# Spatial products of a gated branch interleaved with the first gate step, and squares summed on the vector engine

## The chip, the cores and the metric

The kernel runs on one core of a Trainium2 chip. The metric is the device time of one execution in microseconds. A core has a matmul engine (PE, TensorE) with its own weight-load path, a vector engine (DVE), a scalar engine (ACT), a general engine (POOL, GpSimd) and a queue engine (SP) that here issues nearly all transfers. The engines run their own instruction streams in order and meet only at semaphores.

## The reference, cut to what matters

One layer of a hybrid decoder on T = 288 tokens (256 of a prompt, 32 of eight sequences of four), width 2048. One input projection feeds three gated branches; the third one is touched here:

```
v, u = columns of (modulated h) @ w_in            # 1024 each, 8 heads of 128
vn   = rmsnorm(v, g_v)                            # needs sum over 1024 of v*v, per token
s    = einsum('hts,bnshc->bnthc', tril(w_s), vn) + b_s   # per head: 128 x 128 over the chunk's tokens
y_c  = u * s
branches = y_a @ w_br[0], y_b @ w_br[1], y_c @ w_br[2]
merged   = sum_n sigmoid(gate_n) * branches_n     # gate_n = (modulated h) @ three more 2048x2048 blocks
x = x + gt1 * (merged @ w_o)                      # then a 16-expert MoE of gated MLPs
```

The modulation comes from `c @ w_ada + b_ada`, of which most columns are needed only late and are computed in small pieces ("ada chunks") beside other work.

## The kernel before

All activations lie transposed, [128 features, tile, 288 tokens]. A float32 product is made of three fast ones (high x high, high x low, low x high): ACT writes the rounded head of a weight half (`split_hi`, 8 tiles of 128x128, to `wh`), DVE the rest (`split_lo`, to `wl`), PE runs `half`: 8 times three matmuls of 288 columns (lines 1357 to 1359). Three buffers of `wh`/`wl` rotate, so ACT may write half u+3 only when PE has used half u, and DVE's `split_lo` follows ACT's `split_hi`. A `tile` is two halves, one output tile of 128 features.

Stages, in the order of PE's stream:
- Ada chunks and first projection tiles (0 to 120 us of the trace), then `mix_tile` over 48 projection tiles in eight rounds of six (to 414 us).
- In the last round, between its tiles, the third branch is prepared. After tile s=0: the pool matmuls (line 1398). ACT then squares v into `vsq` (line 734). After tile s=1: `sums(vsq, WT, 7, WT)` multiplies ones into the eight squared tiles and so adds them over features (line 1294, 8 float32 matmuls, 16 records in the trace); DVE waits for `sums_done`, makes the reciprocal root (`rsqrt`) and scales v (line 957). On DVE this stands behind the `split_lo` of halves 2s+3 and 2s+4. After tiles s=3, 4, 5: `vtr`, six groups of transposes of v to token-major (line 1384), copied out by ACT (line 720) and DVE (line 963) in turns.
- Then, by itself, the spatial loop: for each of 8 heads, two 128x128x128 products and one 32-row product for the short sequences (lines 1419, 1420; float32, so 4+2 records), into bank 4+h%4. DVE adds the bias and multiplies by u (`yc_ready`), and POOL splits the result into head and rest for the matmuls to come (lines 590, 592). PE waits for `vtok_a`, `vtok_d` before the first head and for `yc_ready` 8 behind the last one.
- Sixteen gate steps (`gates_step`): three gate tiles from `hh`, `hl`; two ada chunks behind tile 0 and two behind tile 2; then three `branch` halves, with `ada_select` behind the second. Sigmoids on ACT, the weighted sum on DVE. The banks 6 and 7 that heads 2, 3, 6 and 7 use are also those of the ada chunks (6) and of `ada_select` (7).
- The output projection (`wo_tile`), the routing, and the MoE (about 1090 to 1565 us), then the final norm.

The transfers of the gate steps come from one SP stream: `ada_load(ot, j)` (1 MB) into one of only two buffers, allowed when the chunk that used it is done (`ada_used`); `gate_load` (1 MB each), `br_load` (1.5 MB). The order is: wait for `mix_mm` 8 (all heads done, because one ada buffer lies over `wst`), ada 0 and 1 of step 0, then per step: ada 2, ada 3, the three gate loads of the next step, ada 0 and 1 of the next step, its branch load. SP waits in this order; whatever stands behind a waiting load waits too.

Of the kernel before, what the change touches and what calls it, by code (L numbers as in the profile page):

```python
# [25 lines left out]
ALU = mybir.AluOpType  # L26
ACT = mybir.ActivationFunctionType
AX_X = mybir.AxisListType.X
# [3 lines left out]
KT = D // P  # L32
# [3 lines left out]
T = TP + TS  # L36
# [3 lines left out]
WT = W // P  # L40
# [17 lines left out]
SQ_BEFORE = 5  # L58
# [4 lines left out]
MIX_TILES = 48  # L63
MIX_RING = 6
# [42 lines left out]
def build(nc, x_in, c_in, conv_in, pool_in, par_in, inv_in, w_ada, w_mix, w_gt, w_br, w_o, pool_w, w_s, b_s,  # L107
          w_r, b_r, w_gate, w_up, w_down, y_out, conv_out, pool_out, v_out):
    ctx = ExitStack()
    with ctx:  # L110
# [11 lines left out]
        def region(off, end, *parts):  # L122
# [41 lines left out]
        vsq, = region(o_x, o_x + 12 * KB, ("vsq", [P, WT, T], F32))  # L164
# [26 lines left out]
        wr, mod, par, ident, ones, tri, iota, sel, w4, br, valid, lg, mk, cb, rk, sc, rnd = region(o_p, o_end, *lasting)  # L191
# [6 lines left out]
        a1, a2, v_var, v_rs, v_t = region(  # L198
            o_q2, o_end, ("a1", [P, KT, NSEQ], F32), ("a2", [P, KT, NSEQ], F32), ("v_var", [P, T], F32),
            ("v_rs", [P, T], F32), ("v_t", [P, T], F32))  # L200
# [27 lines left out]
        bank = [ctx.enter_context(nc.psum_tensor(f"bank{k}", [P, 512], F32)) for k in range(8)]  # L228

        def sem(name):  # L230
            return ctx.enter_context(nc.semaphore(name))
# [18 lines left out]
        sums_done, pool_mm, vtr_done, mix_mm = (sem(n) for n in ("sums_done", "pool_mm", "vtr_done", "mix_mm"))  # L250
# [4 lines left out]
        sq_ready, std_ready, part_ready, hh_ready, hi_ready = (  # L255
            sem(n) for n in ("sq_ready", "std_ready", "part_ready", "hh_ready", "hi_ready"))
        hp_ready = sem("hp_ready")
        tile_saved = sem("tile_saved")
        yb_ready, vtok_a, sig_ready, mh_ready, thi_ready, exp_ready, lgp_ready = (
            sem(n) for n in ("yb_ready", "vtok_a", "sig_ready", "mh_ready", "thi_ready", "exp_ready", "lgp_ready"))  # L260
# [8 lines left out]
            sem(n) for n in ("exp_in", "mk_ready", "rounds_ready", "oh_ready", "gc_ready", "xg_d", "hid_ready",  # L269
                             "ylo_ready", "acc_ready", "round_ready", "y_ready"))  # L270
        ya4_ready = sem("ya4_ready")
        wcol_done, wcol_ready, y_done = (sem(n) for n in ("wcol_done", "wcol_ready", "y_done"))
        shift_sums, shifts_spread, shift_logits = (sem(n) for n in ("shift_sums", "shifts_spread", "shift_logits"))
        u_ready, u15_ready, u15s_ready, seq_done, seq_ready = (
# [591 lines left out]
        def _(dve):  # L866
# [81 lines left out]
            for s in range(MIX_RING):  # L948
                for k in (2 * s + 3, 2 * s + 4):
                    split_lo(mix_then_gates(MIX_IT - 1, k))  # L950
                if s == 1:

                    dve.wait_ge(sums_done, 2)
                    rsqrt(bank[7][:, 0:T], W, 2)
                    for f in range(WT):
                        v = proj[:, 4 * WT + f, :]
                        dve.scalar_tensor_tensor(v, v, par[:, C_GV + f:C_GV + f + 1], v_rs[:], ALU.mult, ALU.mult)\
                            .then_inc(vn_ready, 1)
                if s >= 3:
                    u = 2 * (s - 3) + 1  # L960
                    n = TT[u // 2][1]
                    dve.wait_ge(vtr_done, u + 1)
                    dve.tensor_copy(vtok[0:n, u // 2, 512:1024], bank[7][0:n, :]).then_inc(vtok_d, 1)

            for h in range(WT):
                dve.wait_ge(mix_mm, h + 1)
                b = bank[4 + h % 4]
                u = proj[:, 5 * WT + h, :]
                tt(b[:, 0:TP].rearrange("p (n t) -> p n t", n=2), b[:, 0:TP].rearrange("p (n t) -> p n t", n=2),
                   bs[:, h, :].unsqueeze(1).broadcast_to([P, 2, P]), ALU.add)  # L970
                chain.link(tt(smp(b[:, TP:T]), smp(b[:, TP:T]), bs[:, h, 0:NL].unsqueeze(1).broadcast_to([P, NB, NL]),
                              ALU.add))
                tt(u, b[:, 0:T], u, ALU.mult).then_inc(yc_ready, 1)
# [4 lines left out]
                tt(ml[:, f0:f1, :], merged[:, f0:f1, :], mh[:, f0:f1, :].bitcast(F32), ALU.subtract).then_inc(ml_ready, 1)  # L978

            def gates_step(ot, unit):
                split_lo(unit(ot, 3))
                for k in range(4, 10):
                    if k == 9 and unit is gates_then_wo:
                        for part_ in range(len(MERGED_PARTS) - 1):
                            merged_rests(part_)
                    split_lo(unit(ot, k))
                br0 = ot * GATE_HALVES + (MIX_HALVES + 6 + NSPL)
                dst = merged[:, ds(ot, 1), :].rearrange("p a t -> p (a t)")
                dve.wait_ge(sig_ready, ot * 3 + (3 + 3))  # L990
                dve.wait_ge(w_used, br0 + 1)
                tt(gt[:, 0, :], bank[3][:, 0:T], sig[:, 0, :], ALU.mult)
                split_lo(unit(ot, 10))
                dve.wait_ge(w_used, br0 + 2)
                chain.link(tt(gt[:, 1, :], bank[4][:, 0:T], sig[:, 1, :], ALU.mult))
                chain.link(tt(dst, gt[:, 0, :], gt[:, 1, :], ALU.add))
                if unit is not gates_then_wo:
                    split_lo(unit(ot, 11))
                save_mod(ot + ADA1_BLOCKS, ot * 4 + 2 * KT)
                dve.wait_ge(w_used, br0 + 3)  # L1000
                chain.link(tt(gt[:, 0, :], bank[5][:, 0:T], sig[:, 2, :], ALU.mult))
                tt(dst, dst, gt[:, 0, :], ALU.add).then_inc(merged_ready, 1)

            with dve.Fori(0, KT - 1) as ot:
                chain.loop(ot, 3)
                gates_step(ot, gate_unit)
            chain.end(KT - 1)
            gates_step(KT - 1, gates_then_wo)
# [273 lines left out]
        def _(pe):  # L1282
# [5 lines left out]
            def sums(src, n, b, q_of):  # L1288

                for f in range(n):  # L1290
                    if f % q_of == 0:
                        sums.quarter += 1
                        pe.wait_ge(sq_ready, sums.quarter)
                    last = mm(bank[b][:, 0:T], ones[:], src[:, f, :], start=f == 0, stop=f == n - 1)
                last.then_inc(sums_done, 1)
# [92 lines left out]
            for s in range(MIX_RING):  # L1388
                mix_tile(MIX_IT - 1, s)
                if s == 0:  # L1390
                    pe.wait_ge(masked, 1)
                    for f in range(WT):
                        g = f // 2
                        pe.wait_ge(d_ready, 2 * g + 2)
                        if f >= 2:
                            pe.wait_ge(yb_ready, f - 1)
                        for k in range(2):
                            last = mm(bank[6 + f % 2][:, 0:T], pw[:, g, k, f % 2, :], proj[:, 4 * (2 * g + k) + 3, :],
                                      start=k == 0, stop=k == 1)
                        last.then_inc(pool_mm, 1)  # L1400
                if s == 1:
                    pe.wait_ge(yb_ready, WT)
                    sums(vsq, WT, 7, WT)
                if s == 3:
                    pe.wait_ge(vn_ready, WT)
                if s >= 3:
                    vtr(2 * (s - 3))
                    vtr(2 * (s - 3) + 1)

            pe.wait_ge(vtok_a, 3)  # L1410
            pe.wait_ge(vtok_d, 3)
            for h in range(WT):
                b = bank[4 + h % 4]
                if h >= 4:
                    pe.wait_ge(yc_ready, h - 3)
                elif h < 2:
                    pe.wait_ge(tile_saved, MIX_RING + MIX_TILES)
                for c in range(2):
                    mm(b[:, P * c:P * c + P], vtok[:, c, P * h:P * h + P], wst[:, h, :], start=True, stop=True)
                mm(b[:, TP:T], vtok[0:TS, 2, P * h:P * h + P], bd[:, h, :], start=True, stop=True).then_inc(mix_mm, 1)  # L1420
# [5 lines left out]
                          (ysp[:, 4 * WT:5 * WT, :], ysp[:, 5 * WT:6 * WT, :])][n]  # L1426
                half(gate_unit(ot, 6 + n), 3 + n, hi, lo, 0, True, True)

            def gates_step(ot):
                for n in range(3):  # L1430
                    pe.wait_ge(sig_ready, ot * 3 + (n + 1))
                    tile(gate_unit, ot, 2 * n, n, hh, hl)
                    if n == 0:
                        pe.wait_ge(part_ready, ot + ADA1_BLOCKS + 1)
                        for j in range(2):
                            ada_chunk(adaw[j], j, ada_loaded[j], ot * 32 + 16)
                for j in range(2, 4):
                    ada_chunk(adaw[j % 2], j, ada_loaded[j % 2], ot * 32 + 32)
                pe.wait_ge(merged_ready, ot + 1)
                for n in range(3):  # L1440
                    branch(ot, n)
                    if n == 1:
                        ada_select(ot + ADA1_BLOCKS)

            pe.wait_ge(yc_ready, WT)
            with pe.Fori(0, KT) as ot:
                gates_step(ot)

            for q in range(4):
# [336 lines left out]
```

## Time and profile before

| | us |
|---|---|
| median of 3 runs (1588.86 to 1597.56) | 1595.71 |
| the profiled execution | 1596.44 |
| its span, first to last instruction | 1594.7 |
| PE busy | 1523.0 (96%) |
| DVE / ACT / POOL busy | 583.6 / 472.7 / 250.3 |
| mean granted TensorE clock | 0.984 |
| HBM traffic | 286 GB/s over the span |

### The profile page before, as it was taken

All of it is one profiled execution on the core that took longest, in us unless ns stands there. A gap on an engine that the chain in (4) does not pass through costs nothing.

```text
span 1594.7 us, 26577 instructions
## 1 busy us (share of the span) xinstructions
PE 1523.0 (96%) x10373; PEld 1186.2 (74%) x10373; DVE 583.6 (37%) x979; ACT 472.7 (30%) x598; POOL 250.3 (16%) x421
## 2 busy tenths in 40 slices
PE   5889999999999999999999999999999999999995
PEld 2569999999889899898998999996445445345443
DVE  2334444434433334333334335544122222222225
ACT  2223333334244334444334433333101101101103
POOL 0005998601400000000000002443000000000001
PEclk9899999999799999999999999999999999999997
DMA  9997555442267675676665677427999999999992
GB/s 375 415 392 252 169 173 178 162 161 80 93 266 290 262 290 234 235 290 277 275 264 224 269 292 303 169 79 311 377 421 421 420 421 422 422 422 422 421 422 83
DMA packets 65535, 456.71 MB, mean 286 GB/s; under 512 B 7712, under 2 KB 8096, under 8 KB 12624
## 3 DMA queue, kind: packets, MB, share of 16 engines
q1 hardware_dynamic: 64768, 454.66, 71.8%
q0 software_dynamic: 720, 1.41, 0.3%
q8 instruction: 30, 0.49, 0.1%
q14 instruction: 17, 0.14, 0.0%
HBM read 452.93 MB, written 3.12 MB: 286 GB/s over the span
## 4 chain that ended last, share of the span: by engine, by line
PE 83%; DMA 13%; DVE 2%; issue 1%; ACT 1%; SPq 0%; DVEq 0%; ACTq 0%; PEldq 0%
PE bank L1357 18%; PE bank L1359 17%; PE bank L1358 17%; PE bank L1590 10%; PE bank L1629 5%; DMA ada<-in_w_ada 5%; DMA dring<-in_w_down 5%; PE bank L1303 4%; DMA ring<-in_w_up 3%; PE bank L1557 2%; PE bank L1571 1%; PE bank L1572 1%; PE bank L1312 1%; PE bank L1608 1%; DMA x<-in_x 1%
## 5 line engine op out<-in xcount | busy, mean ns | idle before, releaser
L874 DVE TENSOR_TENSOR wl<-mixw,wh 128x1024 fp32r<-128x1024 f32 x212 | 272.7, 1287 | 438.4 <-ACT wh L666 431.8
L1357 PE MATMUL bank<-hh,wh 128*128 128x288 f32 x1440 | 429.6, 298 | 1.4 <-DVE proj L874 1.4
L1358 PE MATMUL bank<-hl,wh 128*128 128x288 f32 x1440 | 425.8, 296 | 0.0
L1359 PE MATMUL bank<-hh,wl 128*128 128x288 f32 x1440 | 424.3, 295 | 0.0
L666 ACT ACTIVATE wh<-mixw 128x1024 fp32r<-128x1024 f32 x212 | 224.4, 1059 | 332.6 <-PE bank L1359 326.3
L1357 PEld LDWEIGHTS bank<-hh,wh 128*128 128x128 f32 x1440 | 270.8, 188 | 15.0 <-issue 14.9
L1359 PEld LDWEIGHTS bank<-hh,wl 128*128 128x128 f32 x1440 | 272.1, 189 | 0.0
L1358 PEld LDWEIGHTS bank<-hl,wh 128*128 128x128 f32 x1440 | 271.4, 188 | 0.1
L1590 PE MATMUL bank<-ring,xg 128*64 128x512 f32 x512 | 231.8, 597 | 4.8 <-DMA ring<-in_w_up 3.0
L1592 PE MATMUL bank<-ring,xg 128*64 128x512 f32 x512 | 232.1, 598 | 0.0
L1590 PEld LDWEIGHTS bank<-ring,xg 128*64 128x64 f32 x512 | 65.3, 136 | 122.2 <-issue 118.4
L1629 PE MATMUL bank<-dring,hid 128*64 128x512 f32 x512 | 113.0, 595 | 7.9 <-DMA dring<-in_w_down 3.9
L1357 PE MATMUL bank<-ysp,wh 128*128 128x288 f32 x384 | 116.4, 303 | 0.0
L1358 PE MATMUL bank<-ysp,wh 128*128 128x288 f32 x384 | 112.9, 294 | 0.0
L1359 PE MATMUL bank<-ysp,wl 128*128 128x288 f32 x384 | 112.6, 293 | 0.0
L1629 PEld LDWEIGHTS bank<-dring,hid 128*64 128x64 f32 x512 | 36.8, 137 | 78.8 <-issue 71.3
L874 DVE TENSOR_TENSOR wl<-brw,wh 128x1024 fp32r<-128x1024 f32 x48 | 58.8, 1226 | 99.4 <-ACT wh L666 99.4
L600 POOL MEMSET shp<- 128x512 f32 x1 | 0.5, 530 | 555.1 <-DVE x L874 555.1
L1357 PEld LDWEIGHTS bank<-ysp,wh 128*128 128x128 f32 x384 | 72.1, 188 | 13.4 <-issue 13.4
L648 POOL TENSOR_TENSOR sq<-sq 128x288 f32<-128x288 f32 x7 | 5.9, 847 | 467.0 <-ACT sq L853 467.0
L1357 PE MATMUL bank<-mh,wh 128*128 128x288 f32 x256 | 76.0, 297 | 1.7 <-DVE wl L874 1.7
L874 DVE TENSOR_TENSOR scaled<-bank,mod 128x32 f32<-128x32 f32 x128 | 18.3, 185 | 157.3 <-PE bank L1557 157.3
(275 smaller groups left out, 2059.5 us busy)
## 6 DMA issues: line engine op xcount, KB each, us to landing
adaw<-in_w_ada SPq DMA_DIRECT2D x64, 1024.0 KB, 5.8
ring<-in_w_gate SPq DMA_DIRECT2D x64, 1024.0 KB, 16.9
ring<-in_w_up SPq DMA_DIRECT2D x64, 1024.0 KB, 18.8
dring<-in_w_down SPq DMA_DIRECT2D x64, 1024.0 KB, 17.6
mixw<-in_w_gt SPq DMA_DIRECT2D x48, 1024.0 KB, 8.4
mixw<-in_w_mix SPq DMA_DIRECT2D x42, 1024.0 KB, 4.9
ada<-in_w_ada SPq DMA_DIRECT2D x32, 1024.0 KB, 15.7
brw<-in_w_br SPq DMA_DIRECT2D x16, 1536.0 KB, 9.4
```

Of the source, the lines that this page charges most:

```text
L666: act.activation(dst, src, ACT.Copy).then_inc(hi_ready, 1)
L874: return dve.tensor_tensor(out, a, b, op)
L1303: last = mm(bank[6][32 * q:32 * q + 32, :], cT[:, 4 * j + q, :], buf[:, q, :], start=j == 0, stop=j == ADA_CHUNKS - 1, tile_position=(0, 3 ...
L1312: last = mm(bank[7][:, NSEQ * c:NSEQ * c + NSEQ], part[:, P * c:P * c + P], sel[:, 0:NSEQ], start=True, stop=True)
L1357: mm(out, wh[:, s, k, :], hi[:, first + k, :], start=start and k == 0, stop=False)
L1358: mm(out, wh[:, s, k, :], lo[:, first + k, :], start=False, stop=False)
L1359: last = mm(out, wl[:, s, k, :], hi[:, first + k, :], start=False, stop=stop and k == HALF - 1)
L1557: last = mm(bank[b + h][:, 0:T], y[:, P * (8 * h + j):P * (8 * h + j) + P], sT[before][:], start=part_ == 0, stop=part_ == 1)
L1571: mm(bank[b][:, 256 * d:256 * d + 256], thi[:, t_, f0:f0 + P], oh[:, t_, :], start=t_ == 0, stop=False)
L1590: a = mm(bank[e][0:CAP, :], xg[:, kt, slots], ring8[wg][:, k, :], start=kt == 0, stop=kt == KT - 1, tile_position=(0, 0))
L1592: b = mm(bank[e][CAP:2 * CAP, :], xg[:, kt, slots], ring8[wu][:, k, :], start=kt == 0, stop=kt == KT - 1, tile_position=(0, CAP))
L1629: last = mm(bank[2 + b][CAP * e:CAP * e + CAP, :], hid[e][:, c, :], dring[(16 + 2 * c + e + 3) % 12][:, 512 * b:512 * b + 512], start=c == ...
```

## The change

The squares of v are added over their eight tiles by DVE (`tensor_reduce` of `vsq`, 2304 elements a partition, into `v_t`), and PE does one ones-matmul with the result in place of eight; PE waits for it with a new semaphore `vsum_ready`. The spatial loop is no longer a stage of its own: heads 0 to 3 stand behind the first tile of gate step 0 and heads 4 to 7 behind its second; DVE's part of the heads stands between the `split_lo` calls of that step (two heads before each of k = 4 to 7). In step 0 the ada chunks 0 and 1 move from behind tile 0 to behind tile 2, directly before chunks 2 and 3. The wait for `yc_ready` 8 moves there too. Step 0 is written out and the loop runs from 1. SP's stream, ACT's and POOL's are unchanged.

```diff
@@ DVE, last mix round
                 if s == 1:
-
+                    dve.wait_ge(sq_ready, SQ_BEFORE)
+                    dve.tensor_reduce(v_t[:], vsq[:].rearrange("p f t -> p t f"), AX_X, ALU.add).then_inc(vsum_ready, 1)
                     dve.wait_ge(sums_done, 2)
@@ DVE, heads
-            for h in range(WT):
+            def spatial(h):
                 dve.wait_ge(mix_mm, h + 1)
...
-            def gates_step(ot, unit):
+            def gates_step(ot, unit, first=False):
                 split_lo(unit(ot, 3))
                 for k in range(4, 10):
+                    if first and k < 8:
+                        spatial(2 * k - 8)
+                        spatial(2 * k - 7)
...
-            with dve.Fori(0, KT - 1) as ot:
+            gates_step(0, gate_unit, True)
+            with dve.Fori(1, KT - 1) as ot:
                 chain.loop(ot, 3)
+                chain.at -= 3
@@ PE, last mix round
                 if s == 1:
                     pe.wait_ge(yb_ready, WT)
-                    sums(vsq, WT, 7, WT)
+                    pe.wait_ge(vsum_ready, 1)
+                    mm(bank[7][:, 0:T], ones[:], v_t[:], start=True, stop=True).then_inc(sums_done, 1)
@@ PE, heads
-            pe.wait_ge(vtok_a, 3)
-            pe.wait_ge(vtok_d, 3)
-            for h in range(WT):
+            def spatial(h):
                 b = bank[4 + h % 4]
                 if h >= 4:
                     pe.wait_ge(yc_ready, h - 3)
-                elif h < 2:
+                elif h == 0:
+                    pe.wait_ge(vtok_a, 3)
+                    pe.wait_ge(vtok_d, 3)
                     pe.wait_ge(tile_saved, MIX_RING + MIX_TILES)
@@ PE, gate step
-            def gates_step(ot):
+            def gates_step(ot, first=False):
+                if first:
+                    pe.wait_ge(tile_saved, MIX_RING + MIX_TILES - 3)
                 for n in range(3):
                     pe.wait_ge(sig_ready, ot * 3 + (n + 1))
                     tile(gate_unit, ot, 2 * n, n, hh, hl)
-                    if n == 0:
+                    if first and n < 2:
+                        for h in range(4 * n, 4 * n + 4):
+                            spatial(h)
+                    if n == (2 if first else 0):
+                        if first:
+                            pe.wait_ge(yc_ready, WT)
                         pe.wait_ge(part_ready, ot + ADA1_BLOCKS + 1)
                         for j in range(2):
                             ada_chunk(adaw[j], j, ada_loaded[j], ot * 32 + 16)
...
-            pe.wait_ge(yc_ready, WT)
-            with pe.Fori(0, KT) as ot:
+            gates_step(0, True)
+            with pe.Fori(1, KT) as ot:
                 gates_step(ot)
```

## Rows read from the trace of the kernel before

**Rows 1.** The page: busy time, share of the span, instructions.
```profile
PE 1523.0 (96%) x10373; PEld 1186.2 (74%) x10373; DVE 583.6 (37%) x979; ACT 472.7 (30%) x598; POOL 250.3 (16%) x421
```
**Rows 2.** The chain of waits, 362 to 500 us: start, length, what.
```profile
403.74 1.78 PE bank L1384 x16
...
413.78 1.47 issue
415.25 0.68 PE bank L1419 x4
415.94 0.33 PE bank L1420 x2
...
426.04 1.15 PE bank L1419 x4
427.19 0.57 PE bank L1420 x2
...
428.82 0.32 issue
429.15 0.60 PE bank L1357
```
**Rows 3.** Windows: length, busy PE, PEld, DVE, ACT, POOL (records); granted clock, DMA, GB/s.
```profile
51.60:55.00 3.40, 2.04 (x19) 1.14 (x18) 1.42 (x2) 1.06 (x1) 0.00 (x0) 1.00 1.02 424
...
980.00:983.50 3.50, 1.79 (x13) 1.58 (x13) 1.57 (x2) 1.06 (x1) 0.00 (x0) 1.00 1.01 421
...
413.50:416.90 3.40, 1.93 (x14) 1.40 (x12) 2.21 (x5) 1.56 (x2) 0.00 (x0) 1.00 0.00 0
...
420.30:423.70 3.40, 3.40 (x14) 2.82 (x13) 1.98 (x6) 0.00 (x0) 2.44 (x4) 0.50 0.00 0
...
430.50:433.90 3.40, 3.40 (x16) 3.40 (x16) 0.00 (x0) 0.00 (x0) 0.00 (x0) 0.50 1.01 426
```
**Rows 4.** Timeline of PE around the sum of squares: start, length, instruction.
```profile
378.73 4.04 PE L1294 MATMUL bank<-vsq,ones 128*128 128x288 f32 x16
382.40 0.51 PE L1357 MATMUL bank<-hh,wh 128*128 128x288 f32 x1
```
**Rows 5.** Timeline of DVE: a split in the last round; the last copy of vtok.
```profile
380.32 1.23 DVE L874 TENSOR_TENSOR wl<-mixw,wh 128x1024 fp32r<-128x1024 f32 x1 [2.21 <-ACT wh L666]
...
414.48 0.67 DVE L963 COPY vtok<-bank 32x512 f32<-32x512 f32 x1
```
**Rows 6.** Timeline of ACT: squaring v.
```profile
372.94 2.12 ACT L734 ACTIVATE vsq<-proj 128x2304 f32<-128x2304 f32 x1
```
**Rows 7.** DVE's groups by form: a long float32 pass.
```profile
L874 DVE TENSOR_TENSOR xa<-xa,v_rs 128x4608 f32<-128x4608 f32 x1 | 5.0, 4960 | 0.0
...
L1103 DVE TENSOR_REDUCE top<-lg 128x15 f32<-128x60 f32 x2 | 0.4, 216 | 0.1
```
**Rows 8.** Timeline of PE in gate step 0: the ada chunks, and what follows them.
```profile
437.86 1.92 PE L1303 MATMUL bank<-adaw,cT 128*32 128x512 f32 x16
439.71 0.40 PE L1357 MATMUL bank<-hh,wh 128*128 128x288 f32 x1
...
452.70 1.92 PE L1303 MATMUL bank<-adaw,cT 128*32 128x512 f32 x16
454.56 0.40 PE L1357 MATMUL bank<-ysp,wh 128*128 128x288 f32 x1
```
**Rows 9.** Timeline of SP's queue, 439 to 446 us: ada 2 and 3, gate loads.
```profile
439.15 1.17 SPq L382 DMA_DIRECT2D adaw<-in_w_ada  x2
440.63 5.41 SPq L373 DMA_DIRECT2D mixw<-in_w_gt  x3
```
**Rows 10.** Line 382, 439.5 to 440.5 us (the load of ada chunk 3): its issue, its landing.
```profile
L382 SPq DMA_DIRECT2D adaw<-in_w_ada x1: 342/342/342, 440.0 to 440.0; - x1
...
DMA to landing us min/median/max: 7.9/7.9/7.9
```
**Rows 11.** Line 382, 439.0 to 439.6 us (the load of ada chunk 2).
```profile
DMA to landing us min/median/max: 4.8/4.8/4.8
```
**Rows 12.** Line 373, 440 to 442 us (two gate loads right behind).
```profile
DMA to landing us min/median/max: 9.8/10.7/11.6
```

More of the change, by code:

```diff
@@ L271, in build @@
         ya4_ready = sem("ya4_ready")
+        vsum_ready = sem("vsum_ready")
         wcol_done, wcol_ready, y_done = (sem(n) for n in ("wcol_done", "wcol_ready", "y_done"))
```

## The prediction

> **What bounds the kernel now.** I read the page first: PE has a matmul in flight for 96% of the span [rows 1], so PE's stream is the path, and the change matters by what it does to that stream between 378 and 455 us. The chain of waits over that stretch is next, and it names three things that are not dense work [rows 2]. PE stands from 413.78 to 415.25 before the first head, because DVE's last copy of vtok ends at 414.48 + 0.67 = 415.15 [rows 5]. Then come the heads, to 427.76. Then PE stands again, to 429.15, for DVE's last head. The windows add what the chain doesn't say [rows 3]: the clock is 1.00 in 413.5 to 416.9, a window with the wait and the first, thin products in it, and 0.50 behind it. A stretch in the middle of the heads, 420.3 to 423.7, has PE busy all the time and still shows 0.50; and 430.5 to 433.9, dense gate matmuls, runs at 0.50 too, 16 records where the full clock makes 25 (96 records in the 12.99 us of two tiles, [rows 8]). The heads themselves cost 0.68 + 0.33 = 1.01 us each at the full clock and 1.15 + 0.57 = 1.72 us at half [rows 2]. So the stage from 413.78 until PE begins the branch halves at 454.56 takes 40.78 us [rows 2, 8], and some 10 us of that is waiting or the low clock. That is all the change can win there.
>
> **Part 1: the sum of squares.** Removed: the 16 records of line 1294, whose issue took 382.40 - 378.73 = 3.67 us of PE [rows 4]. Added: a reduce on DVE and two records (3.67 x 2/16 = 0.46 us). PE has to wait for the reduce, and what decides is where it stands in DVE's stream: behind the split_lo of half 2s+4, which needs ACT's split, which needs the half that PE finishes as it reaches the sum. In the trace that split starts at 380.32 and ends at 381.55 [rows 5]. vsq has been there since 372.94 + 2.12 = 375.1 [rows 6], so nothing was late before; the new wait is DVE's place in line.
> The reduce reads 2304 elements a partition. No row has one of that size. The long float32 pass took 4960 ns for 4608 elements, 1.08 ns each [rows 7], so 2.5 us; that is the row nearest in kind and size and I take it. Ends: 2.1 us, ACT's pass over the same 2304 elements [rows 6]; and 8.3 us, from 216 ns for a reduce of 60 elements [rows 7], which is nearly all fixed cost and so far too high. A gain from it is excluded, since PE does nothing meanwhile.
> So: 381.55 + 2.5 = 384.05, + 0.32 for DVE's signal to reach PE (428.82 to 429.15, [rows 2]) = 384.37, + 0.46 = 384.83, against 382.40: **+2.4 us**. PE is idle for 5.5 us in it, where it was busy before. Behind it DVE's root and scaling and ACT's splits move by the same amount as PE does, so no second wait arises.
>
> **Part 2: the clock at that wait.** The trace shows the clock falling after less: a window with 2.04 us of mostly thin PE work and 1.36 us of nothing (51.6 to 55.0) was followed by half clock, and so was 413.5 to 416.9; 1.7 us of nothing inside dense work (980.0 to 983.5) was not [rows 3]. 5.5 us of nothing is far beyond all of these. The price of a fall: dense work at half for a stretch like 430.5 to 433.9, 3.4 us, half of it lost [rows 3]: **+1.7 us**. Ends: 0 (it holds), 3.4 us (it lasts twice as long).
> The Trainium skill (TensorE: Matmul & The Clock Gate, Part 1, "HAM oscillation") warns of this: gaps in PE's work re-throttle it, and the work behind the gap starts cold. By it both waits that this change makes pay. By that page alone, though, PE's busy-ness would keep the clock up, and the heads, with PE busy throughout, should have had it back; the row of 420.3 to 423.7 shows they did not. [...]
>
> **Part 3: the heads inside gate step 0.** Removed: the wait of 1.47 us (DVE's copy now has a whole tile to arrive), the wait of 1.39 us, the low clock of seven heads and of the first 4.7 us of tile 0. Added: nothing on PE. Step 0 from 413.78: tile 0, four heads, tile 1, four heads, tile 2. Two tiles took 452.70 - 439.71 = 12.99 us [rows 8], so 6.5 each, 19.5 for three. Heads: 8 x 1.01 = 8.1 us, with dense tiles on both sides of each four. Low end 0.67 each (six records at the 0.111 us that the transposes have, 1.78/16, [rows 2]), high end 1.72.
> Are the weights ready? Halves 0 to 2 are split before the stage. DVE's half 3 needs only PE's half 0 and ends some 5.6 us into the stage (half a tile, 3.25, then ACT's and DVE's split, 1.23 [rows 5] at most each). From then on DVE alternates two heads, each an estimated 1.1 us, and a split; halves 4 and 5 are split by about 16 us and PE needs them at 21. Heads 4 and 5 on DVE wait for PE's second block, and the splits of halves 6 and 7 are queued behind them, but PE needs those only in the branches. POOL's splits follow DVE head by head and are wanted only in the third branch half. So nothing of this is exposed, with several us to spare.
>
> **Part 4: the four ada chunks in a row.** Here the change takes away a cover. Before, chunks 0 and 1 ran behind tile 0, and the refills of their two buffers had two tiles, 13 us, to land. Now chunk 2 follows chunk 1 directly. SP may issue ada 2 only when chunk 0 is done; it did so at 439.15, 1.29 us after chunk 0 began (437.86), and ada 3 at 439.98, 2.12 us after [rows 8 to 10]. They landed 4.8 and 7.9 us later [rows 10, 11]. Counting from the start of chunk 0: chunk 2 can begin at 1.29 + 4.8 = 6.1, chunk 3 at 2.12 + 7.9 = 10.0, and the last is done at 10.0 + 0.93 = 10.95 us (a pair takes 439.71 - 437.86 = 1.85). Without the waits four chunks are 3.7. **The new stall is 7.2 us.** Low end: ada 3 lands in 4.8 us too, then chunk 3 follows chunk 2 and all is done at 7.95. High end: it lands like the slower gate load behind it, 11.6 us [rows 12], 14.65; the third gate load, which before was issued late, at the end of the 5.41 us of [rows 9], now has its permission already and shares the bandwidth with it. I take 7.9, the same load's own row. Chunk 0 itself isn't late: ada 0 and 1 are issued when head 7 is done, a tile (6.5 us) ahead.
> PE idles for about 4 and 3 us with one thin chunk between, so by part 2 the clock falls here as well: +1.7 us, same ends. The gate loads of step 1 stand behind ada 3 on SP and go out about 3 us later than before; they are wanted only after the first branch half, and I cost that at nothing, with 1 to 3 us to spare.
>
> **The sum.** Stage from 413.78: 19.5 + 8.1 + 10.95 + 1.7 = 40.25 us against 40.78, **-0.5 us**. With parts 1 and 2: +2.4 + 1.7 - 0.5 = **+3.6 us**. Everything later hangs on PE's progress (the MoE's first weights are released by it), so it passes on. The profiled execution took 1596.44 (span 1594.7 and 1.7 around it), so 1600.0; on the median of 1595.71 it would be 1599.3. I say 1600. What was a gain of 10 us is taken back in two places where PE now waits for something that used to be hidden.
>
> **Rivals.**
> (a) The heads starve the clock also between dense tiles. For: in the trace the thin products never got it back. Against: at the first two heads it was still 1.00, and each block lasts only 4 us between dense tiles. If it falls in the first block: six heads at half, 6 x 0.71 = 4.3, and 3.4 us of half clock in each of tiles 1 and 2, 3.4 lost: +7.7, total +11.3, **1607.7**. It decides from about 4.5 us of extra loss on; this is the case that ends slower.
> (b) The clock holds at both waits: -3.4, total +0.2, **1596.6**. For: 980.0 to 983.5. Against: those waits are two to three times shorter.
> (c) The refills do not stall: 7.2 and 1.7 us less, total -5.3, **1591.1**. For: nothing in the trace but the shortest landings; SP's order and two buffers speak against.
> (d) The strided reduce is as slow as the small one: 5.8 us more, **1605.8**.
>
> **How the numbers follow.** Forecast 58%, (a) 17%, (b) 12%, (c) 8%, (d) 5%. The forecast's own range is 1595 to 1606: its low ends together (reduce 2.1, chunk 3 early, clock half as dear) take about 5 off, its high ends (chunk 3 at 11.6, clock twice as dear at one place) add about 6. The range that should hold it reaches to (c) and (a): 1590 to 1609. A measurement of this kernel tells about 0.5%, 8 us, from no change: below 1587.7 I see only (c) with luck, 7%; above 1603.7 lie (a), (d) and the top of the forecast, 23%; the rest, 70%.
>
> **What would show it.** Line 1294 gone, and PE idle for 5 to 6 us before one ones-matmul, released by DVE's reduce of about 2.5 us; the granted clock at 0.50 behind it. No wait at 413.8; eight heads in two blocks of 4 us at clock 1.00. Behind tile 2, two chunks, a gap of about 4 us for a DMA, a chunk, a gap of about 3 us, a chunk, then the clock at 0.50 in the branches. From step 1 on, every step as long as before. Wrong if the heads show 0.50, if the gaps at the chunks are absent, or if the reduce is not what PE waits for.

## The result, and the profile after

The changed kernel took 1601.03 us (median of 7 runs, 1599.21 to 1603.13) against 1595.71 before (1588.86 to 1597.56); the ratio is 1.0042, 95% interval 1.0026 to 1.0057, about 6.7 us slower; the two medians alone are 5.3 us apart. The profiled execution took 1601.03, its span 1599.3 (before 1594.7). I had said 1600, 3.6 us slower, through two new waits of PE and the clock behind each. Both are there.

The page: less work on PE (before: [rows 1]), more time.
```profile
PE 1520.7 (95%) x10359; PEld 1181.4 (74%) x10359; DVE 583.2 (36%) x980; ACT 472.7 (30%) x598; POOL 248.7 (16%) x421
```
The sum of squares. The timeline of PE (start, length, instruction, idle time before it and its releaser), where before PE went on at 382.40 [rows 4]:
```profile
385.94 1.30 PE L1411 MATMUL bank<-v_t,ones 128*128 128x288 f32 x2 [6.73 <-DVE v_t L954]
386.62 0.85 PE L1364 MATMUL bank<-hh,wh 128*128 128x288 f32 x1
```
and that of DVE:
```profile
380.63 1.22 DVE L875 TENSOR_TENSOR wl<-mixw,wh 128x1024 fp32r<-128x1024 f32 x1 [2.21 <-ACT wh L667]
381.78 4.01 DVE L954 TENSOR_REDUCE v_t<-vsq 128x288 f32<-128x2304 f32 x1
```
PE waits 6.73 us for a reduce that begins as soon as the split in front of it is done [rows 5] and takes 4.01 us. (The whole trace runs some 0.3 us later here than before, from its start on.)

The windows (length, busy PE, PEld, DVE, ACT, POOL, granted clock, DMA share, GB/s) show what the clock did:
```profile
385.90:391.69 5.79, 5.75 (x22) 5.49 (x23) 3.79 (x5) 0.44 (x1) 0.00 (x0) 0.50 0.01 3
...
426.80:430.60 3.80, 3.80 (x26) 3.15 (x25) 2.79 (x7) 2.64 (x3) 1.59 (x3) 1.00 0.00 0
437.10:440.90 3.80, 3.80 (x26) 3.16 (x25) 2.79 (x7) 1.35 (x2) 1.69 (x3) 1.00 0.00 0
447.30:453.10 5.80, 2.28 (x18) 0.31 (x16) 1.23 (x1) 1.35 (x2) 0.00 (x0) 1.00 0.56 196
453.20:459.10 5.90, 3.90 (x17) 0.50 (x17) 0.00 (x0) 0.00 (x0) 0.00 (x0) 0.50 0.97 378
459.10:463.40 4.30, 4.30 (x18) 4.30 (x19) 0.00 (x0) 0.60 (x1) 0.00 (x0) 0.50 1.01 427
```
Half clock behind the sum until 391.7; both blocks of heads, four heads in 3.8 us each, at 1.00 (before: 0.50, [rows 3]); half clock again from about 453 to 463.4. In between lie the ada chunks (PE's timeline):
```profile
447.45 1.07 PE L1310 MATMUL bank<-adaw,cT 128*32 128x512 f32 x8
448.79 1.07 PE L1310 MATMUL bank<-adaw,cT 128*32 128x512 f32 x8 [0.27 <-DMA adaw<-in_w_ada]
453.94 1.94 PE L1310 MATMUL bank<-adaw,cT 128*32 128x512 f32 x8 [4.09 <-DMA adaw<-in_w_ada]
457.14 1.94 PE L1310 MATMUL bank<-adaw,cT 128*32 128x512 f32 x8 [1.26 <-DMA adaw<-in_w_ada]
459.01 0.61 PE L1364 MATMUL bank<-ysp,wh 128*128 128x288 f32 x1
```
What [rows 8] showed as two pairs of 1.9 us, 13 us apart, is now one stretch of 11.56 us (447.45 to 459.01), with 5.6 us of waits for DMA; the last two chunks take 1.9 us each, not 0.93, because the clock is low by then. The loads were issued 1.29 and 2.61 us after chunk 0 began and landed (last number, us; [rows 10, 11] before):
```profile
adaw<-in_w_ada SPq DMA_DIRECT2D x1, 1024.0 KB, 5.2
adaw<-in_w_ada SPq DMA_DIRECT2D x1, 1024.0 KB, 7.0
```
The account, trace against trace, from the chains of waits (start, length, what). Before:
```profile
471.63 1.85 PE bank L1303 x16
971.74 9.91 DMA x<-in_x
1296.33 23.91 DMA dring<-in_w_down
```
After:
```profile
418.48 1.86 PE bank L1391 x16
478.08 1.85 PE bank L1310 x16
978.19 9.14 DMA x<-in_x
1301.97 22.57 DMA dring<-in_w_down
```
The last transposes end at 420.34 instead of 413.78 [rows 2], +6.6 us; the second step's first ada chunk starts at 478.08 instead of 471.63, +6.4. So the 58 us between cost what they did in the profile before, and all of the loss against it is the sum. Behind the gate steps the difference of the two traces shrinks to the 4.6 us of the spans: a load of x takes 9.14 us on the chain instead of 9.91, one weight load of the MoE 22.6 instead of 23.9, and 0.3 is lost again. No run shows that this is an effect of the change. The kernel before, profiled twice more, had the same two loads at 8.2 and 23.5 us, and at 8.1 and 22.5 us, and spans of 1593.9 and 1593.3: against these the changed kernel is 5.4 and 6.0 us longer.

### The profile page after: what moved, and what is told of

It reads as the page before. It is cut to its first block, busy times and chain, and to the rows that moved or that the text cites. A ratio compares the mean times of both kernels' runs of the same rounds, so it can differ in the third digit from the quotient of the medians.

```text
span 1599.3 us, 26517 instructions
## 1 busy us (share of the span) xinstructions
PE 1520.7 (95%) x10359; PEld 1181.4 (74%) x10359; DVE 583.2 (36%) x980; ACT 472.7 (30%) x598; POOL 248.7 (16%) x421
## 4 chain that ended last, share of the span: by engine, by line
PE 82%; DMA 14%; DVE 2%; ACT 1%; issue 1%; SPq 0%; DVEq 0%; ACTq 0%; PEldq 0%
PE bank L1364 18%; PE bank L1366 17%; PE bank L1365 17%; PE bank L1605 10%; PE bank L1644 5%; DMA ada<-in_w_ada 5%; DMA dring<-in_w_down 5%; PE bank L1310 5%; DMA ring<-in_w_up 3%; PE bank L1572 2%; PE bank L1319 1%; PE bank L1586 1%; PE bank L1587 1%; DMA adaw<-in_w_ada 1%; PE bank L1623 1%
## 5 line engine op out<-in xcount | busy, mean ns | idle before, releaser
L875 DVE TENSOR_TENSOR wl<-mixw,wh 128x1024 fp32r<-128x1024 f32 x212 | 268.9, 1269 | 447.5 <-ACT wh L667 441.6
## 6 DMA issues: line engine op xcount, KB each, us to landing
ring<-in_w_up SPq DMA_DIRECT2D x64, 1024.0 KB, 18.5
```

The costliest lines, as they stand in the source:

```text
L875: return dve.tensor_tensor(out, a, b, op)
```

## The experiments

Each is timed beside the kernel before on the same chip; kernels of one group share those runs. The kernel before scatters more than any other: of its 24 runs in the first group, 8 lie between 1587.1 and 1591.7, 15 between 1595.2 and 1599.1, one between. So small ratios to it depend on its mix, and I compare the medians of one group with each other as well.

### First group: the two parts apart, and the two mends

**The sum back on PE**
```diff
-  pe.wait_ge(vsum_ready, 1); mm(bank[7][:, 0:T], ones[:], v_t[:], ...)
+  sums(vsq, WT, 7, WT)          # and no reduce on DVE
```

> The changed kernel with the sum of squares back on PE (eight ones-matmuls, no reduce); the heads stay inside gate step 0. In the profile of the changed kernel, PE's vtr ends 6.6 us later than before and all of that arises between 379 and 392 us; from there to the second step's first ada chunk it takes 57.7 us against 57.9. Theory (the sum costs 6 us, the interleaving gives nothing net): ratio to before 0.999 to 1.001, no wait at the sum. Rival (the interleaving itself costs, the sum little): ratio 1.002 to 1.004.

Measured: 1594.15 (1592.0 to 1596.5, 12 runs), ratio 0.9997 (0.9981 to 1.0012). The loss is gone with the reduce: on average over the runs of the kernel before, the interleaving by itself gives nothing and costs nothing. That average hides two cases: 1594.15 is 2.3 us below the median of before's upper group (1596.43) and 5.8 us above that of its lower group (1588.35). Its trace has the same two DMA waits, 4.17 and 1.08 us, at the ada chunks.

**Only the sum on DVE**, in the kernel before
```diff
+  dve.wait_ge(sq_ready, SQ_BEFORE); dve.tensor_reduce(v_t[:], vsq..., AX_X, ALU.add)
-  sums(vsq, WT, 7, WT)
+  pe.wait_ge(vsum_ready, 1); mm(bank[7][:, 0:T], ones[:], v_t[:], ...)
```

> The kernel before with only the sum of squares moved to DVE. Theory: PE waits some 6.8 us for the reduce, the clock falls to half behind it, in all +6 us, ratio 1.003 to 1.005. If the loss of the changed kernel came from the ada refills, the ratio would be about 1.000.

Measured: 1596.23 (1593.7 to 1599.2, 12 runs), ratio 1.0020 (1.0003 to 1.0037): a loss, but about half of what I expected. The trace has the full loss at its place: the last transposes end at 419.78, 6.0 us later than before. It is made up for in the heads, which stand alone as before, with the same wait of 1.47 us ahead of them, but kept the clock in this execution:
```profile
421.30:430.10 8.80, 7.79 (x48) 6.42 (x48) 7.53 (x24) 0.00 (x0) 6.21 (x11) 1.00 0.02 5
```
The heads take 7.8 us (the window holds 1 us of the wait behind them too) against 12.5 before. So the half clock that [rows 3] show there is no fixed part of the kernel before, which the experiment on the gap below takes up.

**All heads behind tile 0, ada chunks 0 and 1 behind tile 1, chunks 2 and 3 behind tile 2**, the sum on PE
```diff
-  if first and n < 2:
-      for h in range(4 * n, 4 * n + 4): spatial(h)
-  if n == (2 if first else 0):
+  if first and n == 0:
+      for h in range(WT): spatial(h)
+  if n == (1 if first else 0):
```
(On DVE the eight heads stand ahead of the split k = 4.)

> The sum on PE as before; all eight heads stand behind tile 0 of gate step 0, ada chunks 0 and 1 behind tile 1, chunks 2 and 3 behind tile 2, so each refill has a tile to land. Theory (two buffers refilled without cover and the clock behind it took the gain back): of the changed kernel's 5.6 us of DMA waits, 1.7 us of slow chunks and 2.1 us of half clock nearly all go: ratio 0.994 to 0.996. Rival (thin heads starve the clock): in one block of 8 us of heads the granted clock falls to 0.50 and the ratio stays above 0.997.

Measured: 1586.58 (1583.8 to 1587.3, 7 runs), ratio 0.9946 (0.9926 to 0.9965); 7.6 us below the kernel with the sum on PE and the heads in two blocks. No PE wait is left between 120 and 480 us, and the windows of the heads and of the chunks 0 and 1 show the clock whole:
```profile
421.90:429.60 7.70, 7.70 (x50) 6.41 (x49) 6.53 (x21) 2.64 (x3) 5.19 (x10) 1.00 0.00 0
...
436.20:438.30 2.10, 2.07 (x18) 0.32 (x17) 0.67 (x1) 1.35 (x2) 0.00 (x0) 1.00 0.03 12
```
Here 7.7 us of thin products in a row did not lower the clock: the rival of starving heads is refuted for an unbroken stretch. The run changes two things, the grouping of the heads and the place of the chunks; four heads take 3.9 us in the changed kernel and eight take 7.8 here, so the grouping is worth nothing and the 7.6 us belong to the refills.

**The same, with the sum on DVE and the reduce ahead of the splits**
```diff
   if s == 1:
+      dve.wait_ge(sq_ready, SQ_BEFORE); dve.tensor_reduce(v_t[:], vsq..., AX_X, ALU.add)
   for k in (2 * s + 3, 2 * s + 4): split_lo(...)
```

> As the one with all heads behind tile 0, but with the sum on DVE and the reduce placed before the two splits of that round's tile instead of behind them. Theory (the wait was DVE's place in line, not the reduce as such): the reduce runs from about 375.5 to 379.5, PE waits under 1 us, and the sum is 2 to 3 us cheaper than on PE: ratio 0.992 to 0.995, below the one with the sum on PE. Rival (the reduce of 4 us is simply too slow): PE still waits 3 us or more and the clock falls.

Measured: 1585.10 (1582.5 to 1586.8, 6 runs), ratio 0.9941 (0.9919 to 0.9964). The 6.7 us wait is 0.7 now, so it was the place in line. But the gain over the sum on PE is 1.5 us, not 2 to 3. PE goes on behind the sum at 380.21, 2.2 us earlier than before (382.40), but DVE begins the root only 0.9 us earlier (381.90 against 382.81), and the split of half 7 stands behind the root and the scalings of v. So PE meets a second wait (PE's waits: engine, line, releaser, total, times, longest):
```profile
PE bank L1365 <- DVE wl L875: 0.9, 1, 0.9
PE bank L1412 <- DVE v_t L952: 0.7, 1, 0.7
```

### Second group: place, clock and length

**The changed kernel with the reduce moved ahead of the splits**, nothing else (the diff above).

> The changed kernel with one move: the reduce stands before the two splits on DVE, not behind them. The changed kernel's PE waits 6.7 us for it and then runs 5 us at half clock. Theory (place in line): the wait falls to about 0.7 us, the clock holds, 8 us are saved against the changed kernel, some 2.5 us more than with the sum on PE: ratio to before 0.997 to 0.999. Rival (the 4 us reduce is too slow for this place): 1.000 or more.

Measured: 1594.01 (1592.0 to 1596.4, 12 runs), 7.0 us below the changed kernel, which was not timed beside it (before was 1592.76 here), ratio 1.0003 (0.9989 to 1.0018). In its trace PE waits 0.7 us for the reduce and the clock is 1.00 from 378.9 to 392.0, as the theory says. The ratio misses my bounds, 0.997 to 0.999, and lies where I had put the rival: some 2 us too high, of which 1 us is that 7 and not 8 us were saved (the later split wait, 1.0 us, is there too); the rest is not accounted for, and the mix of before's runs may be it.

**The changed kernel with PE kept busy while it waits**
```diff
+  pe.wait_ge(sq_ready, SQ_BEFORE)
+  for f in range(14): mm(bank[6][:, 0:T], ones[:], vsq[:, f % WT, :], ...)   # result not read
   pe.wait_ge(vsum_ready, 1)
```

> The changed kernel, but PE computes 14 ones-matmuls whose result nobody reads (about 6.8 us) while it waits for the reduce. The wait stays as long, only PE is not idle in it. Theory (the wait and the clock are two separate costs): the granted clock stays 1.00 behind the sum, and the time is 2 us below the changed kernel's: ratio to before 1.002 to 1.004. Rival (no clock cost of its own): the same as the changed kernel, 1.004 to 1.005.

Measured: 1599.30 (1597.4 to 1601.9, 9 runs), ratio 1.0036 (1.0021 to 1.0051). The windows of the wait and of the work behind it:
```profile
379.00:385.90 6.90, 6.90 (x30) 5.10 (x28) 5.29 (x2) 1.35 (x2) 0.00 (x0) 1.00 0.46 152
385.90:392.00 6.10, 6.10 (x44) 6.00 (x45) 4.70 (x8) 1.51 (x2) 0.00 (x0) 1.00 0.01 3
```
The clock stays, 44 records in 6.1 us where the changed kernel has 22 in 5.8. Its transposes end at 417.61 (415.75 + 1.86) against 420.34, 2.7 us. In the medians it is 1.7 us, not timed side by side, and the intervals of the two ratios overlap, so the trace shows the clock's price better than the times.

**The kernel before with the gap ahead of the heads filled**
```diff
+  pe.wait_ge(tile_saved, MIX_RING + MIX_TILES - 2)
+  for f in range(3): mm(bank[3][:, 0:T], ones[:], proj[:, 4 * WT + f, :], ...)   # result not read
   pe.wait_ge(vtok_a, 3)
```

> The kernel before with three ones-matmuls (1.45 us, result not read) in PE's wait of 1.47 us ahead of the first head. The runs of the kernel before lie in two groups, near 1588.5 and near 1596. Theory (the groups are runs in which the clock falls at that gap and stays at half through the heads, and runs in which it holds): with the gap filled the clock holds in nearly all runs, one group near 1588 to 1590 remains, ratio 0.996 to 0.998. Rival (the two groups come from elsewhere, or thin heads lose the clock by themselves): still two groups, ratio 1.000.

Measured: 1591.04, 12 runs, all from 1588.7 to 1594.0: one group. The 26 runs of the kernel before beside it again lie in two, 14 from 1588.5 to 1592.9 and 12 from 1595.8 to 1599.0. Ratio 0.9986 (0.9972 to 1.0000), a smaller gain than the 0.996 to 0.998 expected; more than half of before's runs were in the lower group this time (14 of 26, against 8 of 24 in the first group of experiments). In the windows of this kernel the heads run at the full clock, which is lost only at the second wait, the 1.4 us behind the heads:
```profile
415.40:423.50 8.10, 7.64 (x48) 6.28 (x47) 7.01 (x23) 0.00 (x0) 5.67 (x10) 1.00 0.01 2
424.40:430.30 5.90, 5.87 (x24) 5.88 (x25) 0.00 (x0) 0.00 (x0) 2.88 (x5) 0.50 0.80 333
```

**Three contiguous adds in place of the reduce**, with the early place and all heads behind tile 0
```diff
-  dve.tensor_reduce(v_t[:], vsq[:].rearrange("p f t -> p t f"), AX_X, ALU.add)
+  tt(vsq[:, 0:4], vsq[:, 0:4], vsq[:, 4:8], ALU.add); tt(vsq[:, 0:2], vsq[:, 0:2], vsq[:, 2:4], ALU.add)
+  tt(v_t[:], vsq[:, 0], vsq[:, 1], ALU.add)
```

> All heads behind tile 0, the sum on DVE ahead of the splits, and three contiguous adds (1152, 576, 288 elements) in place of the strided reduce. By rows of the same sizes the adds take 1.36 + 0.75 + 0.46, about 2.6 us against the 4.4 us of the reduce in that place. Theory: PE's waits of 0.7 us at the sum and 0.9 us at a later split go, ratio 0.992 to 0.994, 1.5 us below the kernel with the early reduce. If the reduce's length did not matter any more there, the two are equal.

Measured: 1585.08 (1583.5 to 1587.4, 6 runs), ratio 0.9950 (0.9930 to 0.9970): no gain over the early reduce (1585.10, timed in the other group). The adds take 2.6 us and the wait at the sum is gone, but the split wait has grown by what was saved:
```profile
PE bank L1367 <- DVE wl L875: 1.7, 1, 1.7
```
That split (half 7) stands on DVE behind the root and the eight scalings of v, a chain that begins when PE has the sum and the split of half 6 is done. A shorter sum cannot move it.

### Third group

**The split of half 7 ahead of the scalings**
```diff
   rsqrt(bank[7][:, 0:T], W, 2)
+  split_lo(mix_then_gates(MIX_IT - 1, 7))       # and not at s == 2
   for f in range(WT): ...
```

> The kernel with all heads behind tile 0 and the three early adds, and the split of half 7 taken ahead of the eight scalings of v on DVE. With the early adds PE no longer waits at the sum, but 1.7 us for that split at 391 us. Theory (the adds' gain was only moved to the next wait): without it 1.7 us less than that kernel, no PE wait between 373 and 412 us, ratio to before 0.992 to 0.995 (before itself varies by its two groups). Rival (v's scaling is then late for the transposes at 394 us): PE waits there and the time is equal.

Measured: 1582.51 (1581.7 to 1585.0, 4 runs), ratio 0.9915 (0.9899 to 0.9932): the best version, faster than both kernels, by the medians (of different groups) 2.6 us below the one with the three adds, where I expected 1.7, and 18.5 us below the changed one. PE's window over the whole preparation has no gap left:
```profile
373.00:393.50 20.50, 20.50 (x152) 20.18 (x151) 14.77 (x21) 9.37 (x11) 1.18 (x2) 1.00 0.16 52
```

**The squares written token by token, so that the reduce reads contiguously**, in the changed kernel
```diff
-  act.activation(vsq[:], proj[...], ACT.Square)
+  act.activation(vsq[:] seen as [p, t, f], written as "p f t", proj[...], ACT.Square)
```

> The changed kernel with the squares written token by token, so that the reduce reads its 2304 elements one after the other. The strided reduce took 4.01 us, 1.74 ns an element. Theory (the stride costs): about 2.5 us, and PE waits 5.2 us in place of 6.7. Rival (a reduce over groups of eight costs this much in any order): again about 4.0 us and the same time as the changed kernel. ACT's square may take longer than 2.12 us since it writes with the stride now.

Measured: 1598.14 (1597.7 to 1600.5, 10 runs), ratio 1.0027 (1.0011 to 1.0044). DVE's and ACT's rows:
```profile
382.95 2.55 DVE L954 TENSOR_REDUCE v_t<-vsq 128x288 f32<-128x2304 f32 x1
```
```profile
374.44 4.85 ACT L735 ACTIVATE vsq<-proj 128x2304 f32<-128x2304 f32 x1
```
The stride between the elements is what made 4.01 us out of 2.55. It doesn't vanish: ACT takes 4.85 instead of 2.12 us [rows 6] to write with a stride, which is hidden here. PE's wait is 5.3 us, so even a reduce of the length I assumed waits behind its place in line.

**The kernel before, two more profiles**

> The kernel before, unchanged, for one more profile. In a run of its lower group (1587 to 1593) the theory of the gap expects the granted clock at 1.00 through the eight heads, which then take about 8 to 9 us in place of 12.5; in one of the upper group (1595 and more) it is 0.50 from the second head on, as in the first profile.

> The kernel before, unchanged, for a second more profile: as the other one, heads at clock 1.00 if its time is below 1593, at 0.50 if above 1595.

They took 1595.65 and 1594.99 us, in the upper group and just below its edge, and both have the half clock through the heads, as [rows 3]; the first:
```profile
417.50:427.50 10.00, 10.00 (x37) 8.33 (x36) 5.93 (x18) 0.00 (x0) 7.49 (x13) 0.50 0.00 0
```
No run of the lower group came with a profile, so for that group the clock is shown only indirectly: by the kernel with the gap filled, and by the mean granted clock of the runs (0.986 to 0.992 for the eight lower ones of the first group, 0.980 to 0.987 for the fifteen upper ones).

## Why the prediction was right, and where not

**Part 1, the sum: mechanism right, size too small.** PE waits for DVE's place in line, and moving the reduce ahead takes 6.0 of the 6.7 us away. The term that was mis-sized is the reduce, "2.5 us": I priced it by the cost per element of a contiguous pass twice as long, and it reads eight elements that lie 1152 bytes apart: 4.01 us. That is 1.5 of the 2.1 us that I missed in parts 1 and 2.
**Part 2, the clock there: right, a little dearer.** Half clock lasted until 391.7. PE's next tile began 3.9 us late and the transposes ended 6.2 us late, so the clock took 2.3 us and not 1.7. PE kept busy in the wait keeps the clock. The bare price of the sum is 6.2 us against the 4.1 of my sum.
**Part 3, the heads: right.** From the start of tile 0 to the end of tile 2 it took 27.2 us (420.27 to 447.45), predicted 27.6. No 0.50 in either block, so rival (a) did not come about; eight heads in a row do not bring it about either.
**Part 4, the ada chunks: right.** 11.56 us (447.45 to 459.01), predicted 10.95. Split otherwise than I had it: the second wait was 1.3 and not 3.0 us, since the half clock had made chunk 2 twice as long in the meantime and ada 3 landed in 7.0 us; and chunk 1 waited 0.3. The clock behind it took 2.1 us (4.3 us at half). That the refills and not the interleaving itself ate the gain is shown by giving each refill a tile: 7.6 us back.
**The sum: close in part by luck.** Predicted were +4.1 for the sum of squares and -0.5 for the stage, together +3.6. The traces show +6.2 and -0.1 there, together +6.1. The spans of the two profiles differ by only 4.6, mostly because the one profile of the kernel before on which I built had two slow loads late in it (x at 9.91 us, one weight load of the MoE at 23.91). My "it passes on" holds within 1 us against the two later profiles of that kernel; what was too small was the sum itself, by 2.5 us, 2.1 of them in parts 1 and 2.
**What I did not see.** I took [rows 3] as the kernel's fixed behaviour. Its own three times, 1588.86 beside 1595.71 and 1597.56, already hinted at the two groups. As far as the gap experiment shows, the clock holds through the heads in the lower group, so that against it the interleaving has less than my 10 us to win and loses: 5.8 us with the sum on PE. That the forecast fits as a difference too is luck: the profile under my sum and the median of before both fell into the upper group. Three of before's seven runs beside the result took 1588.86 to 1591.53, and to these the changed kernel is 9.5 to 12.2 us slower by its median. Rival (b), the clock holding at both waits, and (c), the refills not stalling, were refuted by the trace; (d), the slow reduce, was true by a quarter of its 5.8 us.

What stays open: what decides in a run of the kernel before whether the clock falls at the gap ahead of the heads, and, since no run of the lower group was profiled, whether that alone makes the two groups.

## What to carry to other kernels

Work moved from a busy engine to an idle one is paid for at the instruction that it stands behind, not at the engine's busy share: look up where the operand is ready, and put it there in the stream; then ask what on that engine comes next, and who waits for that. When buffers are few, the work between two uses of a buffer is the cover of its refill: chunks moved together lose it. Each long wait of the matmul engine had a second price here, in the clock behind it: 2.3 us behind the 6.7 us at the sum, and 2.1 us behind the 5.6 us at the chunks, besides the slower chunks. And a kernel whose runs lie in two groups needs a profile of each before a sum is built on one.

## What the runs showed of the hardware

- A reduce of 2304 float32 elements per partition, over groups of eight, took 4.01 us with 1152 bytes between the elements of a group (4.37 us in its earlier place) and 2.55 us when they are contiguous. ACT's square of 2304 elements took 2.12 us with a contiguous output and 4.85 with a strided one.
- 1.47 us of nothing, followed by thin products, went with half clock for 17 us in all three profiles of the kernel before (416.9 to 433.9 in the first). With the same gap the kernel with only the sum on DVE kept the clock through the heads in its profile, and so did the one with the gap filled; both lost it behind the next gap, 1.4 us of nothing that follows the heads. 7.7 us of the same products directly behind dense ones did not lower it (one profile each of four kernels). Where the heads ran at 0.50, PE busy all the time, the clock was still 0.50 at their end; it rose 4.7 us into the dense tile behind them (first profile).
- Runs of one and the same kernel lie in two groups whose medians are 6 to 8 us (0.4 to 0.5%) apart; with one gap of 1.5 us filled with useless work, 12 of 12 runs lay at or below 1594.0, where 12 of the 26 of the unchanged kernel beside them lay at 1595.8 or more.
- The same load of x took 8.1, 8.2 and 9.9 us, and the same weight load of the MoE 22.5, 23.5 and 23.9 us, in three profiles of one kernel.
